# A third buffer for value pages, page products laid at even distances, and the second half of the first modulation taken between chunks

## The diff under test

1. **Third buffer.** `v_third` (four pages) lies in columns of `ab` that units 20 to 23 write later. Quads 0, 1 and 2 use it alone, one after the other; from quad 3 on, quads go round `kv_ring` 0 to 3, `kv_ring` 4 to 7, `v_third`. Reads are counted by a semaphore of their own, `v_used`. The small load `st_rows` moves behind quad 4's load, and its place and that of `k_own` move in `ab`.
2. **Places of the quads.** Quads 0 and 1 go into page units 10 and 11, the others to new places in units 12 to 17 (below). Units 13 to 17 alternate between G[0] and G[1]; the order of the banks for the token transposes behind them is changed to fit. DVE takes group 0 out of AP before it splits the weights of unit 18 (`gather_o(0)`, `place_o(0)` ahead of `step_copy(3, 3)`).
3. **Second half of the first modulation.** `half_products(1)` goes ahead of chunk 3, `half_turn(1)` and `first_chunk(0)`, `(1)` behind it. 16 transposes of `ident` stand ahead of `half_turn(0)` and 40 behind it, into unused columns. ACT and DVE split units 0 and 1 after the modulation's first half instead of before, and DVE makes `front` 4 and 5 early. `first_chunk(6)` and `(7)` move behind page units 4 and 5 and use the buffer `ada_w`; POOL spreads its loads.
4. **Smaller moves.** ACT copies unit 3 out before it splits unit 6. SP reads the first page numbers before it waits for `h`. DVE spreads q (`spread_q`) inside page unit 4 instead of before it.

```diff
+        def v_part(m):
+            return 2 if m < 3 else (m - 3) % 3
+        def v_slot(m, b):
+            return v_third[:, b, :] if v_part(m) == 2 else kv_ring[:, 4 * v_part(m) + b, :]
+        def v_before(m):
+            return m - 1 if m < 3 else m - 3
...
+                if m == 0:
+                    pool.wait_ge(ada_tp, 2)
+                elif m not in (3, 4):
+                    pool.wait_ge(v_used, 4 * v_before(m) + 4)
                 for i in range(4):
-                    pool.wait_ge(page_free, pos + i + 1)
+                    if m in (3, 4):
+                        pool.wait_ge(page_free, 8 + 56 + 4 * (m - 3) + i + 1)
...
-            for j in range(8):
-                v_pages(0, j)
+            for m in range(5):
+                v_pages(m)
+            pool.wait_ge(s_pe, 8)
+            pool.dma_start(st_rows[:, :], a["state_conv"][0].rearrange("b r n -> (b r) n")).then_inc(st_in, 16)
+            for m in range(5, 8):
+                v_pages(m)
...
-            split_hi((0, 0))
-            split_hi((0, 1))
             act.wait_ge(norm[0]["st"], 1)
...
             A(ada_sb[:, 0:256], AP[:, 0:256], ACT.Copy).then_inc(half_cp, 1)
+            split_hi((0, 0))
+            split_hi((0, 1))
...
-            for t in range(4):
+            for t in range(3):
                 step_copy(t // 4, t % 4, t)
+            copy_out(3, 1, ab, 3)
+            split_hi(ahead(0, 3))
...
+            pe.wait_ge(x_cp, KC)
+            for _ in range(16):
+                tr(G[1][:, 896:1024], ident[:, :], ident[:, :])
             half_turn(0)
+            for _ in range(40):
+                tr(G[1][:, 896:1024], ident[:, :], ident[:, :])
 
             def first_rows(n):
+                if n == 3:
+                    half_products(1)
                 if n == 4:
-                    half_products(1)
                     half_turn(1)
+                    first_chunk(0)
+                    first_chunk(1)
...
-            unit(3, 1, of(hn), at(k0=quad(0, 4), k3=quad(0, 5), k4=lambda: p_turn(1, 0), k5=lambda: p_turn(1, 1),
-                                  k6=lambda: p_turn(1, 2)), slot=0)
-            unit(3, 2, of(hn), at(k0=quad(0, 6), k4=quad(0, 7), k5=lambda: own_values(0)), slot=0)
-            unit(3, 3, of(hn), at(k0=quad(1, 0), k3=quad(1, 1), k6=quad(1, 2)), slot=0)
-            turn_o(0)
-            unit(4, 0, of(hn), at(k0=quad(1, 3), k3=quad(1, 4), k6=quad(1, 5)), slot=0)
-            unit(4, 1, of(hn), at(k0=quad(1, 6), k1=turn_state, k4=quad(1, 7), k5=lambda: own_values(1)), slot=0)
+            unit(3, 1, of(hn), at(k0=quad(4), k2=quad(5), k4=lambda: p_turn(1, 0), k5=quad(6, turn_p, 1),
+                                  k6=lambda: p_turn(1, 2)))
+            unit(3, 2, of(hn), at(k0=quad(7), k1=lambda: own_values(0), k4=quad(8)))
+            unit(3, 3, of(hn), at(k0=lambda: turn_o(0), k1=quad(9), k5=quad(10)))
+            unit(4, 0, of(hn), at(k1=quad(11), k5=quad(12)))
+            unit(4, 1, of(hn), at(k0=quad(13), k1=turn_state, k3=quad(14), k6=quad(15), k7=lambda: own_values(1)))
```

More of the change, by code:

```diff
@@ L274, in k_pos @@
         def k_pos(g, n):
[L276 to L282, removed]
-            for j in range(8):
-                half = v_pos(g, 4 * j) // 4 % 2
-                seen[half] += 1
-                VQ_COUNT[g, j] = seen[half]
+            return 32 * g + n
+        def v_part(m):
[4 more added lines that the diff above has]
+            return m - 1 if m < 3 else m - 3
+        VQ_COUNT = [sum(v_part(i) == v_part(m) for i in range(m + 1)) for m in range(16)]
         CV_STEPS = 14
@@ L428, in norm_apply @@
                 for c in chunks:
+                    if nn == 0 and c == 4:
+                        pool.wait_ge(s["mod"], 2)
                     pool.wait_ge(s["u"], c + 1)
@@ L487, in _ @@
                                k_own[:, g, :]).then_inc(out_done, 16)
-            for j in range(8):
-                v_pages(1, j)
+            for m in range(8, 16):
+                v_pages(m)
             for tt in range(4):
@@ L683, in apply_chunk @@
                 sh = SHIFT[nn]
+                if nn == 0 and c == 4:
+                    act.wait_ge(s["mod"], 2)
                 act.wait_ge(s["u"], c + 1)
@@ L1144, in _ @@
             front(0, 0)
-            for c in range(4):
-                if c + 1 < 4:
+            front(0, 1)
+            split_lo((0, 0))
+            back(0, 0)
+            split_lo((0, 1))
+            for c in range(1, 4):
+                front(0, c + 1)
+                back(0, c)
+            front(0, 5)
+            half_turn(1)
+            for c in range(4, KC):
+                if 5 < c + 1 < KC:
                     front(0, c + 1)
                 back(0, c)
-            half_turn(1)
             split_lo((0, 2))
-            front(0, 4)
-            for c in range(4, KC):
-                if c + 1 < KC:
-                    front(0, c + 1)
-                back(0, c)
             V.memset(q_bd[:, :, :, :], 0.0).then_inc(q_rdy, 1)
@@ L1269, in _ @@
                     k_odd(g, 8 * quarter + 2 * k + 1)
+                    if t == 4 and k == 1:
+                        spread_q()
                     if t in (6, 10) and k == 0:
@@ L1726, in _ @@
             pair(0, of(hn), first_rows)
-            first_chunk(0)
-            first_chunk(1)
             unit(0, 2, of(hn))
@@ L1734, in _ @@
             first_chunk(5)
-            first_chunk(6)
             pe.wait_ge(psum_free, 2 + 4)
@@ L1754, in _ @@
             page_unit(4)
+            first_chunk(6)
+            page_unit(5)
             first_chunk(7)
-            page_unit(5)
             page_unit(6)
@@ L1763, in _, with quad @@
             page_unit(10)
-            v_quad(0, 0)
             page_unit(11)
-            v_quad(0, 1)
             def at(**fillers):
                 return lambda k: fillers[f"k{k}"]() if f"k{k}" in fillers else None
-            def quad(g, j):
-                return lambda: v_quad(g, j)
+            def quad(m, turn=None, i=0):
+                return lambda: (v_quad(m), turn and turn(i))
             def turn_state():
```

111 lines of the change are left out of this document (61 added, 50 removed).

## The program it belongs to

```
layer 0:  sh1, sc1, g1, sh2, sc2, g2 = split(silu(c) @ w_ada + b_ada, 6)
          h = rms_norm(x) * (1 + sc1) + sh1
          q, k, v, bg, cg, xin = split(h @ w_in_ab)
          prompt: attention over its own q, k, v
          sample: q against 1024 past keys in 8 pages of 128 (paged cache), the lowest
                  of 4 blocks masked out, softmax, times the value pages, plus own 4 tokens
          conv:   bg * short_conv(cg * xin)
          x += g1 * (concat(attention, conv) @ w_out_ab);  then the MLP
layer 1:  gated spatial mixing, then the MLP;  final rms_norm
```

## Baseline

| | us |
|---|---|
| median of 3 runs | 1405.02 (1404.61 to 1407.68) |
| the profiled execution: its own time | 1406.98 |
| its span in the trace | 1405.0 |
| PE busy | 1350.7 |
| DVE, ACT, POOL busy | 644.6, 454.6, 192.2 |
| mean granted TensorE clock | 0.987 of full |
| page units 4 to 11 | from 82.9 to 183 |
| units 12 to 17 | from about 185 to 262 |

### Profiler output for the unedited kernel

How to read it: one execution, slowest core, us unless ns; L and a number is a source line. 1 busy time by engine, 2 the same in 40 slices (tenths; PEclk the granted TensorE clock), 3 DMA queues, 4 the chain that set the end, 5 groups by cost and what they waited for, 6 DMA issues and landing times.

```text
span 1405.0 us, 26403 instructions
## 1 busy us (share of the span) xinstructions
PE 1350.7 (96%) x10566; PEld 1253.0 (89%) x10566; DVE 644.6 (46%) x1162; ACT 454.6 (32%) x758; POOL 192.2 (14%) x270
## 2 busy tenths in 40 slices
PE   6899987899999999999999999999999999999996
PEld 5779865677888998998999999999999999999996
DVE  3424422384655643333334564567566343443432
ACT  3423421334433523213213331323344331322332
POOL 4200144592220100000000120002101000000000
PEclk9899999999999999999999999999999999999998
DMA  9977677312557256426422213122223223222211
GB/s 343 313 229 229 209 271 239 123 61 90 168 194 240 91 172 226 152 87 233 135 87 90 90 61 116 39 89 92 62 89 105 91 90 90 90 90 90 85 36 64
DMA packets 124652, 191.49 MB, mean 136 GB/s; under 512 B 5820, under 2 KB 100553, under 8 KB 121492
## 3 DMA queue, kind: packets, MB, share of 16 engines
q1 hardware_dynamic: 107844, 118.63, 26.5%
q0 software_dynamic: 16720, 71.64, 14.6%
HBM read 185.63 MB, written 4.62 MB: 135 GB/s over the span
## 4 chain that ended last, share of the span: by engine, by line
PE 88%; DMA 6%; issue 2%; DVE 2%; ACT 1%; SPq 1%; POOL 0%; DVEq 0%; POOLq 0%; ACTq 0%
PE gemm L1512 76%; DMA raw_panels<-in_w_in_ab 2%; PE aux_ps L1547 2%; PE gemm L1659 2%; DMA kv_ring<-in_cache_v 2%; PE stat_ps L1848 1%; PE stat_ps L1671 1%; DMA ada_w<-in_w_ada 1%; PE aux_ps L1706 1%; PE gemm L1810 1%; PE aux_ps L1810 0%; DMA kv_ring<-in_cache_k 0%; SPq L350 0%; DVE y_tok L1495 0%; PE stat_ps L1835 0%
## 5 line engine op out<-in xcount | busy, mean ns | idle before, releaser
L1512 PE MATMUL gemm<-h_split,w_hi 128*128 128x272 f32 (+1 forms) x3328 | 573.8, 295 | 10.7 <-DVE h_split L1019 9.4
L1512 PEld LDWEIGHTS gemm<-h_split,w_hi 128*128 128x128 f32 x3328 | 475.1, 191 | 49.8 <-issue 41.1
L1512 PE MATMUL gemm<-hid_split,w_hi 128*128 128x272 f32 x2304 | 384.0, 288 | 0.0
L1512 PE MATMUL gemm<-h_split,w_lo 128*128 128x272 f32 (+1 forms) x1664 | 348.8, 291 | 0.0
L1512 PEld LDWEIGHTS gemm<-hid_split,w_hi 128*128 128x128 f32 x2304 | 325.6, 188 | 0.1
L592 ACT ACTIVATE w_hi<-raw_panels 128x1024 fp32r<-128x1024 f32 x184 | 193.5, 1052 | 324.6 <-PE gemm L1512 304.9
L950 DVE TENSOR_TENSOR w_lo<-raw_panels,w_hi 128x1024 fp32r<-128x1024 f32 x184 | 226.6, 1232 | 130.0 <-ACT w_hi L592 128.8
L1512 PEld LDWEIGHTS gemm<-h_split,w_lo 128*128 128x128 f32 x1664 | 265.6, 190 | 0.0
L1512 PE MATMUL gemm<-hid_split,w_lo 128*128 128x272 f32 x1152 | 238.1, 288 | 0.0
L1512 PEld LDWEIGHTS gemm<-hid_split,w_lo 128*128 128x128 f32 x1152 | 180.5, 188 | 0.0
L980 DVE TENSOR_TENSOR rtmp<-gemm,adaT 128x32 f32<-128x32 f32 x80 | 15.3, 191 | 219.1 <-PE gemm L1512 219.1
(11 more groups left out here) (289 smaller groups left out, 1100.4 us busy)
## 6 DMA issues: line engine op xcount, KB each, us to landing
raw_panels<-in_w_ff SPq DMA_DIRECT2D x64, 1024.0 KB, 5.4
ada_w<-in_w_ada POOLq DMA_DIRECT2D x34, 1024.0 KB, 5.3
kv_ring<-in_cache_k SPq DMA_DIRECT2D x64, 256.0 KB, 3.1
kv_ring<-in_cache_v POOLq DMA_DIRECT2D x64, 256.0 KB, 4.6
raw_panels<-in_w_in_ab SPq DMA_DIRECT2D x12, 1024.0 KB, 9.3
raw_panels<-in_w_in_c SPq DMA_DIRECT2D x8, 1024.0 KB, 5.7
ada_first<-in_w_ada POOLq DMA_DIRECT2D x8, 512.0 KB, 11.4
ada_e<-in_w_ada POOLq DMA_DIRECT2D x4, 1024.0 KB, 11.5
```

What stands on the lines that cost most here:

```text
L1512: ins = mm(G[slot][:, 512 - T0W * (1 - half):512 + (T0W + rows) * half], w[:, s, k, :], rhs(k, part, T0W * half, T0W + rows * half), start ...
```

## On the chip

The edit saved 1.8% of the run time.

| | before | changed |
|---|---|---|
| median of the runs | 1405.66 us (4 runs, 1404.61 to 1407.68) | 1379.73 us (4 runs, 1378.87 to 1381.64) |
| ratio, 95% interval | | 0.9817 [0.9804, 0.9829] |
| profiled execution | 1406.98 us, span 1405.0 | 1379.47 us, span 1377.8 |
| mean granted clock of PE | 0.987 | 0.996 |

The changed kernel is 25.9 us faster by the medians and 27.5 us by the two profiled executions. The forecast was 1376.7, with a range of 1372.5 to 1384.5: the time lies in it, 3.0 us above the forecast. The sum had been made between profiled executions, and there it said 28.3.

What follows compares the result with a forecast made beforehand. PE, busy 1350.7 of 1405.0 us, bounds the kernel; gains come from its idle or slow-clock time. 9.1 (start) + 19.2 (value pages) = 28.3 us off 1406.98 gives 1378.7, or 1376.7 against the median; range 1372.5 to 1384.5.

Steps and rivals of the forecast that it cites:

- The sum: Whole kernel: 9.1 us at the start plus 19.2 at the value pages, 28.3 off the profiled 1406.98.
- First turn at 30.6: Start, PE: 16 fill transposes at 0.144 us end near 30.6, so the first half turns only 0.4 us earlier.
- The first `w_lo` holds POOL, 0.8 us: Before the first product: DVE's `w_lo` of 1.22 us holds POOL's second `hf` operation; 0.8 us added, between 0 and 1.2.
- First product 37.3, second turn 47.6, chunk 4 at 51.3, the pair's end at 58.0: Start, PE: forecast times in us; the first product 1.3 later than before, the pair's end 4.3 earlier.
- Two `first_chunk` in the wait for chunk 4, and no wait for panel 3: Up to page unit 4: the `first_chunk` move wins 1.9 us, the earlier panel 3 wins 2.9 us.
- Part 1, 9.1 us: Everything up to the first page unit: 9.1 us won, between 5.0 and 9.9.
- Part 2, 19.2 us with 1.0 left over: Value pages: 15.5 us of waits and 4.7 of slow work, 20.2 together, less 1.0 left over; between 12 and 20.2.
- POOL is the thinnest cover, 3.98 against 4.2: Value pages: POOL needs 3.98 us per quad without waiting, only 0.2 below the 4.2 between quads.
- Behind 262 us the change moves next to nothing: Rest of the program: PE follows PE there, so what is won before should reach the end in full.
- 1.96 above the median, so against the median I forecast 1376.7: Final step: the old profiled execution was 1.96 us above its median, so 1378.7 became 1376.7.

Runs made afterwards that it cites:

- e7: The changed kernel with both `w_lo` of the first units ahead of the first `back` on DVE: 1377.58 us, ratio 0.9805.
- the two repeats: One more profiled execution of each kernel, nothing edited: the changed kernel 1377.83 us, the kernel before 1407.6 us.
- e5: The changed kernel with three buffers, but quads 4 to 15 at the old distances and o turned behind unit 15 again: 1381.62 us, ratio 0.9837.
- e10: e5 with DVE's `step_copy(3, 3)` ahead of `gather_o(0)` and `place_o(0)` again, as in the kernel before: 1387.96 us, ratio 0.9863.
- e8: e7's order, with 4 transposes instead of 16 ahead of the first turn and 44 instead of 64 at the start: 1377.54 us, ratio 0.9799.
- e1: The kernel before with only the third buffer, quads' new places, alternate PSUM slots and order of the o gathering: 1388.50 us, ratio 0.9876.
- e2: The kernel before with only the new order up to the first page unit, its value pages kept: 1395.94 us, ratio 0.9928.
- e4: The changed kernel with the third buffer for quads 0 to 2 alone, later quads alternating two page ring halves: 1386.26 us, ratio 0.9862.

## Looking back

### Why the prediction was right, and where it was not

- **First turn at 30.6**: 30.93 and 29.61 in two executions, and about 0.5 us earlier than forecast against the transposes of x in both. A fill transpose costs 0.12 us, not 0.144: the 64 of the earlier trace rows were a mixture of two rates.
- **The first `w_lo` holds POOL, 0.8 us**: the operation took 1.10 where it takes 0.24 alone, so 0.86. Right. The `w_lo` stood from 33.38 to 34.65, the operation began at 33.64 and ended 0.1 us behind the `w_lo`. By the rule of the Trainium skill, SBUF — State Buffer, section Who interferes with whom, the two exclude each other for the whole instruction: the trace agrees, and again in `e7`, where with two `w_lo` in a row the next operation of POOL took 1.23. The reading of the earlier trace rows was off in one point: at 36.52 DVE was not at `uu`, which had ended at 36.44, but at `back` (36.47 to 37.20), an instruction of the same length.
- **First product 37.3, second turn 47.6, chunk 4 at 51.3, the pair's end at 58.0**: 37.45, 47.94, 51.43 and 58.4, though all began 0.9 us later than before. Right; against the transposes of x each is 0.5 to 0.8 us better than forecast.
- **Two `first_chunk` in the wait for chunk 4, and no wait for panel 3**: right. The margin of panel 3 is thin, as `e7` shows.
- **Part 1, 9.1 us**: 9.5 alone on the chip. Which of its pieces carry it is read from the traces and not shown by runs: without the fill, or with the 64 matmuls back behind chunk 3, the time is the same, and no run undoes the early page numbers, the place of `first_chunk` or ACT's order alone.
- **Part 2, 19.2 us with 1.0 left over**: from page unit 4 to unit 17's end the kernel before took 262.03 − 82.92 = 179.1 and the changed one 233.74 − 74.50 = 159.2. Less the wait of 1.2 counted in part 1, and with the 1.0 us of `first_chunk(6)` that moved into the stretch, that is 19.6; the two repeats give 20.1. Right in this stretch, at the upper end, while alone on the chip part 2 gave 16.9 by the medians. The buffer is worth 6.8 us behind quad 2, the order on DVE some 4 to 6 on top of the old places, the places 2.2. The three are not measured from one kernel, and with 4 us or more left over for what no run undoes alone (quads 0 to 2 early in their own buffer, the alternate PSUM slots) they are no exact split.
- **POOL is the thinnest cover, 3.98 against 4.2**: it needs 3.7, so the margin is 0.5. Its answer to a read buffer, put at 0.6, is 0.8 (quad 11 at 214.83, 1.0 long, next loads at 216.66). Right: the one wait that is left, 0.77 at quad 5, has POOL late behind `st_rows`, and at the old distances (`e5`, `e10`) quad 14 waits 2.6 and 2.95, with POOL 1.6 and 1.0 late. The sum had the landing at its median, 4.6; beside a panel it was up to 8.7 (`e8`).
- **"Behind 262 us the change moves next to nothing"**: wrong by 1.0 us. The rest of the program took 1142.97 and, in the repeat, 1143.2; in the changed kernel it took 1144.06 and 1144.04. PE's wait for `P` rose from 0.6 to 0.8, and to 1.4 in the repeat, and the waits for `ada_w` from 0.7 to 1.2, but in the two repeats they were 1.0 and 0.8, which is no rise. By the traces the loss goes with part 2: this stretch took 1144.5 in `e1` and 1142.7 in `e2`, and 1143.5 and 1142.6 in `e5` and `e10`, where the quads stand at the old distances. Why `P` is later was not tried.
- **The step that failed: "1.96 above the median, so against the median I forecast 1376.7".** Between profiled executions the sum said 28.3, and 27.5 and 29.8 were measured (1406.98 − 1379.47, 1407.6 − 1377.83). I subtracted 1.96 as if the changed kernel's profiled execution would be as far above its own median, and it was not. Two thirds of the 3.0 us are this step. The kernel before varies more (1401.5 to 1409.1 in 31 runs, standard deviation 1.9) than the changed one (1377.8 to 1381.6 in nine, 1.1). That its excess comes from the waits which the change removes would fit, but it is argued and not shown. Without the step the forecast is 1378.7, and the 1.0 us that is left is as much as was lost behind unit 17.

### What to carry to other kernels

When a page quad or any load is late, count what lies between its release and its use against issue time plus the slowest landing beside a large load, not the median landing, and ask whether the issuing engine is free when the buffer is. Here two buffers gave 7.4 us for a need of 7 by the median, and the third was worth 6.8 us. Make the sum between profiled executions and do not move it to the median of the old kernel by that kernel's own offset, above all when the change removes what makes it vary. A headline piece can be worth nothing that can be measured while the order of three steps on DVE elsewhere is worth some 4 to 6 us, so undo pieces one at a time.

### What the runs showed of the hardware

The same transposes from ident to an unused bank run at two rates while the granted clock reads 1.00 for both. In the changed kernel's first profile (the figure in brackets is matmuls per us, the granted clock the one behind it):

```profile
9.00:10.00 1.00, 1.00 (x6) 1.00 1.06 381
11.00:12.00 1.00, 1.00 (x7) 1.00 1.05 287
13.00:14.00 1.00, 1.00 (x11) 1.00 1.04 370
```

The rate rose from 6 or 7 to 11 between 11 and 13 us here, and from 7 to 12 between 8 and 11 in `e4`; what makes it rise then no run shows. That moment moved the whole program by 1.4 us between the two executions of the changed kernel, more than several of the edits above.
